# Two expert tables laid side by side, gathered as one row, in a hybrid decoder layer

**Trace summary.** How to read it: one execution, slowest core, us unless ns; L and a number is a source line. 1 busy time by engine, 2 the same in 40 slices (tenths; PEclk the granted TensorE clock), 3 DMA queues, 4 the chain that set the end, 5 groups by cost and what they waited for, 6 DMA issues and landing times.

```text
span 344.6 us, 3143 instructions; the slowest of 8 cores (328.8 to 344.6 us)
## 1 busy us (share of the span) xinstructions
PE 226.4 (66%) x1000; PEld 104.7 (30%) x1000; DVE 169.8 (49%) x465; ACT 90.4 (26%) x208; POOL 158.4 (46%) x150
## 2 busy tenths in 40 slices
PE   6999999999998500571536454645665455655773
PEld 6688993658646300330101010101101110101110
DVE  1878411567314970039972464943444984343501
ACT  3664431475513000040124100211400111400230
POOL 0105080110001787013688873677871478877510
PEclk9899999999999955597675555565555585555599
DMA  6999992999970899907499999999999899999981
GB/s 188 299 333 328 342 313 72 379 289 323 338 257 2 253 308 340 308 11 239 116 319 335 315 338 336 300 312 322 316 338 320 275 304 326 335 319 347 412 345 42
DMA packets 23919, 97.31 MB, mean 282 GB/s; under 512 B 2656, under 2 KB 3168, under 8 KB 22752
## 3 DMA queue, kind: packets, MB, share of 16 engines
q0 software_dynamic: 18432, 67.12, 58.9%
q1 hardware_dynamic: 5472, 30.01, 26.6%
HBM read 96.85 MB, written 0.26 MB: 282 GB/s over the span
## 4 chain that ended last, share of the span: by engine, by line
PE 31%; POOL 15%; issue 14%; DMA 12%; DVE 12%; another core or an unknown queue 11%; ACT 2%; SPq 0%; POOLq 0%; DVEq 0%
POOL v_rows L796 8%; POOL r L796 7%; DMA r<-in_u,expert 7%; DMA v_rows<-in_v,expert 3%; PE ps L323 3%; PE ps L381 3%; PE ps L331 3%; PE ps L332 3%; PE ps L552 2%; PE ps L351 2%; PE ps L398 2%; PE ps L437 2%; DVE r L1011 2%; PE ps L586 2%
## 5 line engine op out<-in xcount | busy, mean ns | idle before, releaser
L586 PE MATMUL ps<-v_rows,rstd_b 128*64 128x512 f32 x256 | 105.4, 923 | 81.4 <-DMA v_rows<-in_v,expert 37.2
L1011 DVE CUSTOM_DVE_ANT_0 r<-r 128x1024 f32<-128x1024 f32 x64 | 78.5, 1227 | 59.0 <-DMA r<-in_u,expert 39.9
L796 POOL DMA_INDIRECT r<-in_u,expert x64 | 71.9, 1124 | 61.2 <-DVE act_in L1011 41.8
L796 POOL DMA_INDIRECT v_rows<-in_v,expert x64 | 67.8, 1060 | 20.0 <-issue 16.2
L586 PEld LDWEIGHTS ps<-v_rows,rstd_b 128*64 128x64 f32 x256 | 19.5, 185 | 167.1 <-issue 121.8
L737 ACT ACTIVATE rstd_b<-tabs,wgt 128x64 f32<-128x64 f32 x64 | 20.2, 343 | 140.8 <-PE ps L586 58.9
L749 POOL TENSOR_TENSOR stat<-stat,half 128x1 f32<-128x1 f32 x3 | 1.7, 555 | 41.3 <-DVE stat L854 41.3
L559 PE MATMUL ps<-small,q_rows 128*128 128x128 f32 x8 | 2.0, 338 | 24.5 <-ACT q_rows L716 24.5
L331 PE MATMUL ps<-x_lo,k_hi 128*128 128x512 f32 (+1 forms) x40 | 15.2, 388 | 0.0
L332 PE MATMUL ps<-x_hi,k_lo 128*128 128x512 f32 (+1 forms) x40 | 15.0, 382 | 0.0
L323 PE MATMUL ps<-x_hi,k_hi 128*128 128x512 f32 (+1 forms) x40 | 11.3, 397 | 2.5 <-ACT x_hi L632 2.5
(11 more groups left out here) (179 smaller groups left out, 332.6 us busy)
## 6 DMA issues: line engine op xcount, KB each, us to landing
r<-in_w_q SPq DMA_DIRECT2D x8, 512.0 KB, 12.4
r<-in_w SPq DMA_DIRECT2D x2, 2048.0 KB, 18.8
r<-in_w_out SPq DMA_DIRECT2D x1, 4096.0 KB, 13.9
r<-in_wq SPq DMA_DIRECT2D x2, 2048.0 KB, 15.4
wq_cd<-in_wq SPq DMA_DIRECT2D x2, 2048.0 KB, 26.7
r<-in_xT SPq DMA_DIRECT2D x8, 256.0 KB, 6.5
k_raw<-in_w_k SPq DMA_DIRECT2D x3, 512.0 KB, 8.1
r<-in_w_v SPq DMA_DIRECT2D x1, 1376.0 KB, 14.3
```

What stands on the lines that cost most here:

```text
L586: mm = pe.matmul(ps[g * OWN:(g + 1) * OWN, MIX_BANK, :], spread[:, n % 4, :], v_rows[:, n % V_RING, g * HALF:(g + 1) * HALF], start=False, ...
L796: pool.indirect_dma_start(rows, None, table, bass.IndirectOffsetOnAxis(ap=expert[:, n // TOPK, n % TOPK:n % TOPK + 1], axis=0)).then_inc(g ...
L1011: dve.tensor_tensor_reduce(products, u_rows[:, n % U_RING, :], h_rep, 1.0, 0.0, ALU.mult, ALU.add, act_in[:, n:n + 1]).then_inc(S["dotted" ...
```

**Starting point.**

| what | value |
|---|---|
| device time, median of 3 runs | 350.41 us (348.7 to 351.89) |
| profiled execution, span of the slowest core | 344.6 us |
| spans of the other cores | 328.8 to 344.5 us |
| PE / DVE / ACT / POOL busy | 226.4 / 169.8 / 90.4 / 158.4 us |
| DMA of the slowest core | 97.31 MB, of which 67.12 MB by the gathers |
| first and last gather issued on that core | 111.5 and 328.0 us |

**Task.**

```
s1, i1 = top_k(s[..., 0, :], 16);  s2, i2 = top_k(s[..., 1, :], 16)
cs, ci = top_k(s1[..., :, None] + s2[..., None, :], 16)      # flattened
eidx = cidx[ci];  gate = softmax(cs)
uc = u[eidx]                                                 # 4096 bytes a row
act = gelu(einsum('cd,ced->ce', h, uc))
vc = v[eidx]
out = einsum('ce,ced->cd', gate * act, vc)
```

**Patch.** The host lays u and v side by side, so one row of 8192 bytes holds both vectors of an expert. One gather per tile brings both into one ring of 9 slots, each of which is free once its tile is mixed. The last four tiles are gathered as half rows, all u parts first and then all v parts, through a table of doubled row numbers (`tail`) that VectorE writes. GELU and weights are formed for two tiles at once instead of four, a batch's weights are formed right behind its last dot product, and the next pair is routed after the fourth dot product of a pair instead of the eighth.

```diff
@@ -47,11 +47,11 @@
 V_WIDTH = (4 * HD, 4 * HD, VALUES, V_COLS)
 SCALE = HD ** -0.5
 TILES = PAIRS * TOPK
-U_RING, V_RING = 8, 10
-V_LAG = 8
+RING = 9
+SPLIT = 4
 WARM_UPS = 12
 OUT_PARTS = 2
-BATCH = 4
+BATCH = 2
 STEPS = 12
 P_RING = 5
 
@@ -119,7 +119,6 @@
     wq_ab = [part(r1, i * KD * 512, KD, 512) for i in range(2)]
     w_q = part(r2, 0, KD, D)
     wo = part(r2, 0, KD, D)
-    u_rows = part(r2, 0, U_RING, D)
     blocks = part(r4, 0, 2, LP, 2 * NB)
     raw_kv = [part(r4, 2 * LP * 2 * NB + i * WRAP, WRAP) for i in range(2)]
     h_rep, hn = part(r4, 0, D), part(r4, D, HALF)
@@ -172,6 +171,7 @@
     ab, ab8, abf = sb("ab", [P, 2, 8], U32), sb("ab8", [P, 2, 8], U32), sb("abf", [P, 2, 8])
     picked = sb("picked", [P, 2, 8])
     expert = sb("expert", [P, PAIRS, TOPK], U32)
+    tail = sb("tail", [P, 2, SPLIT], U32)
     gate, gsum, rgsum = sb("gate", [P, PAIRS, TOPK]), sb("gsum", [P, PAIRS]), sb("rgsum", [P, PAIRS])
     act_in, act_out, wgt = sb("act_in", [P, TILES]), sb("act_out", [P, TILES]), sb("wgt", [P, TILES])
     spread = rstd_b[:, 0:4 * OWN].rearrange("p (s t) -> p s t", s=4)
@@ -184,7 +184,7 @@
         k_landed = sb1("k_raw", [P, 2, KD, P], F32)
         v_hi, v_lo = sb1("v_hi", [P, KD, V_COLS]), sb1("v_lo", [P, KD, V_COLS])
     wq_cd = sb("wq_cd", [P, 2, KD, 512])
-    v_rows = sb("v_rows", [P, V_RING, D])
+    v_rows = sb("v_rows", [P, 10, D])
     hot, q_peer = sb("hot", [P, 16, TOPK]), sb("q_peer", [P, 2, P])
     q_nat, hid = v_rows[:, 0, 0:HALF], v_rows[:, 0, HALF:HALF + CMP_HID]
     hidT = v_rows[:, 0, HALF + CMP_HID:].rearrange("p (h q) -> p h q", h=2)
@@ -195,6 +195,10 @@
     probsT = v_rows[:, 5, :].rearrange("p (s c q) -> p s c q", s=2, c=TT)
     wq = wq_ab + [wq_cd[:, i] for i in range(2)]
     k_raw = [k_landed[:, 0], k_landed[:, 1], t_n[:, :, :].rearrange("p s (k c) -> p (s k) c", c=P)]
+    slots = [r2[:, i * 2 * D:(i + 1) * 2 * D] for i in range(4)]
+    slots += [v_rows[:, 2 * i:2 * i + 2, :].rearrange("p k c -> p (k c)") for i in range(5)]
+    u_part = lambda n: slots[n % RING][:, 0:D]
+    v_part = lambda n: slots[n % RING][:, D:2 * D]
     ps = ctx.enter_context(nc.psum_tensor("ps", [P, 8, 512], F32))
 
 
@@ -202,7 +206,7 @@
         sem(n) for n in ("small_in", "own_in", "tabs_in", "v_in", "w2_in", "wo_in", "keys_in", "gains_in", "out_done"))
     xT_in, k_in, q_in, wq_in = sems("xT_in", KD), sems("k_in", 5), sems("q_in", KD), sems("wq_in", PAIRS)
     w1_in, kc_in = sems("w1_in", 2), sems("kc_in", 2)
-    u_got, v_got = sems("u_got", U_RING), sems("v_got", V_RING)
+    rows_got, u_got, v_got = sems("rows_got", RING), sems("u_got", SPLIT), sems("v_got", SPLIT)
 
     names = ("zeroed kc_high kc_low squared x_high x_low k_high k_low v_high v_low own_squared half_set rstd_set own_summed "
              "own_mean own_rstd own_scaled squares_added squares_summed mean_kept diagonal rstd_spread rstd_kept "
@@ -210,7 +214,7 @@
              "hid_made hid_kept hid_turned hidT_kept comp_made comp_kept t_n_set t_s_set t_c_set "
              "scored shifted expd sink_expd scaled p_turned pT_kept weighed c_scored c_shifted c_expd c_scaled c_turned "
              "cT_kept attended oT_kept out_made res_added h_squared h_summed h_mean h_rstd h_scaled h_turned hT_kept h_spread "
-             "pq_made pq_kept pq_turned pqT_kept s_made best_found routed gated gate_exp gate_sum dotted geluded weights_set "
+             "pq_made pq_kept pq_turned pqT_kept s_made best_found routed tail_set gated gate_exp gate_sum dotted geluded weights_set "
              "spread_set mixed f_squared f_summed f_mean f_rstd f_done dve_own").split()
     S = {n: sem("s_" + n) for n in names}
 
@@ -227,6 +231,20 @@
     PQ_BANK, PQT_BANK, PS_BANK = 1, 2, (6, 4, 3, 5)
     MIX_BANK, F_SUM_BANK = 0, 2
     comp = bank(COMP_BANK)
+
+    def got_u(eng, n):
+
+        if n < TILES - SPLIT:
+            eng.wait_ge(rows_got[n % RING], 16 * (n // RING + 1))
+        else:
+            eng.wait_ge(u_got[n - (TILES - SPLIT)], 16)
+
+    def got_v(eng, n):
+
+        if n < TILES - SPLIT:
+            eng.wait_ge(rows_got[n % RING], 16 * (n // RING + 1))
+        else:
+            eng.wait_ge(v_got[n - (TILES - SPLIT)], 16)
 
     def put_blocks(copy, kv):
 
@@ -581,10 +599,10 @@
             pe.matmul(bank(MIX_BANK), ident, h2, start=True, stop=False)
             for n in range(TILES):
                 pe.wait_ge(S["spread_set"], n + 1)
-                pe.wait_ge(v_got[n % V_RING], 16 * (n // V_RING + 1))
+                got_v(pe, n)
                 for g in range(2):
                     mm = pe.matmul(ps[g * OWN:(g + 1) * OWN, MIX_BANK, :], spread[:, n % 4, :],
-                                   v_rows[:, n % V_RING, g * HALF:(g + 1) * HALF], start=False, stop=(n == TILES - 1))
+                                   v_part(n)[:, g * HALF:(g + 1) * HALF], start=False, stop=(n == TILES - 1))
                 mm.then_inc(S["mixed"], 1)
             pe.wait_ge(S["f_squared"], 1)
             pe.matmul(ps[:, F_SUM_BANK, 0:1], pairsum, stat[:, 8:9], start=True, stop=True).then_inc(S["f_summed"], 1)
@@ -792,32 +810,28 @@
                 distances(j)
             root(S["h_mean"], 4, S["h_rstd"])
 
-            def gather(table, n, rows, got):
-                pool.indirect_dma_start(rows, None, table, bass.IndirectOffsetOnAxis(
-                    ap=expert[:, n // TOPK, n % TOPK:n % TOPK + 1], axis=0)).then_inc(got, 16)
-
-            def gather_u(n):
-                if n >= U_RING:
-                    pool.wait_ge(S["dotted"], n - U_RING + 1)
-                gather(w["u"], n, u_rows[:, n % U_RING, :], u_got[n % U_RING])
-
-            def gather_v(n):
-                if n >= V_RING:
-                    pool.wait_ge(S["mixed"], n - V_RING + 1)
-                gather(w["v"], n, v_rows[:, n % V_RING, :], v_got[n % V_RING])
+            def gather(table, rows, at, got):
+                pool.indirect_dma_start(rows, None, table, bass.IndirectOffsetOnAxis(ap=at, axis=0)).then_inc(got, 16)
+
+            def free_slot(n):
+                if n >= RING:
+                    pool.wait_ge(S["mixed"], n - RING + 1)
 
 
             pool.wait_ge(S["out_made"], 1)
             pool.wait_ge(S["best_found"], 1)
-            gather_u(0)
-            gather_v(0)
-            for n in range(1, TILES + V_LAG):
-                if n < TILES:
-                    if n == 1 or n % (TOPK // 2) == 0:
-                        pool.wait_ge(S["routed"], 2 * n // TOPK + 1)
-                    gather_u(n)
-                if n > V_LAG:
-                    gather_v(n - V_LAG)
+            for n in range(TILES - SPLIT):
+                if n == 1 or (n and n % (TOPK // 2) == 0):
+                    pool.wait_ge(S["routed"], 2 * n // TOPK + 1)
+                free_slot(n)
+                gather(w["uv"], slots[n % RING], expert[:, n // TOPK, n % TOPK:n % TOPK + 1], rows_got[n % RING])
+            halves = w["uv"].rearrange("e (c d) -> (e c) d", c=2)
+            pool.wait_ge(S["tail_set"], 2)
+            for k in range(SPLIT):
+                free_slot(TILES - SPLIT + k)
+                gather(halves, u_part(TILES - SPLIT + k), tail[:, 0, k:k + 1], u_got[k])
+            for k in range(SPLIT):
+                gather(halves, v_part(TILES - SPLIT + k), tail[:, 1, k:k + 1], v_got[k])
             root(S["f_mean"], 8, S["f_rstd"])
 
         @block.vector
@@ -1005,10 +1019,10 @@
 
             def dot(n):
 
-                dve.wait_ge(u_got[n % U_RING], 16 * (n // U_RING + 1))
+                got_u(dve, n)
                 if n:
                     dve.wait_ge(S["dotted"], n)
-                dve.tensor_tensor_reduce(products, u_rows[:, n % U_RING, :], h_rep, 1.0, 0.0, ALU.mult, ALU.add,
+                dve.tensor_tensor_reduce(products, u_part(n), h_rep, 1.0, 0.0, ALU.mult, ALU.add,
                                          act_in[:, n:n + 1]).then_inc(S["dotted"], 1)
 
             def weights(b):
@@ -1110,11 +1124,15 @@
             dve.wait_ge(S["pq_made"], 2)
             for n in range(TILES):
                 dot(n)
-                if n % BATCH == 1 and n >= BATCH:
-                    weights(n // BATCH - 1)
-                if n % TOPK == TOPK // 2 - 1 and n // TOPK + 1 < PAIRS:
+                if n % BATCH == BATCH - 1:
+                    weights(n // BATCH)
+                if n % TOPK == 3 and n // TOPK + 1 < PAIRS:
                     route(n // TOPK + 1)
-            weights(TILES // BATCH - 1)
+                if n == TILES - 2 * TOPK + 3:
+                    dve.wait_ge(S["routed"], 2 * PAIRS)
+                    for c in range(2):
+                        dve.tensor_scalar(tail[:, c, :], expert[:, PAIRS - 1, TOPK - SPLIT:], 2.0, float(c),
+                                          ALU.mult, ALU.add).then_inc(S["tail_set"], 1)
 
             finish_mean(8, S["f_summed"], S["f_mean"])
             dve.wait_ge(S["f_rstd"], 1)
@@ -1162,7 +1180,7 @@
```

(2 more changed lines are left out.)

**Outcome.** Run time went down by 4.3%.

The changed kernel takes 335.31 us (median of 4 runs, 333.96 to 337.41), against 350.31 us before (348.7 to 351.89). The ratio is 0.9569, with a 95% interval of 0.9528 to 0.961. It is 15.0 us faster.

A forecast was written before the change was run, and what follows sets the result against it. The prediction took the gathers' bytes at 328 GB/s to set the pace for about 205 us of the stage, the rest being gaps. Terms -1 - 4 - 2.5 + 3 = -4.5 us gave 346 us, range 335 to 358 us.

The forecast's parts named there:

- The early gap: Transfer gap near 150 us, 9 us at 24 GB/s, while ScalarE's copy stood 26.8 us; predicted 3 us more idle.
- The ring argument: Nine slots hold 9.4 MB against 10.5 MB issued before; no tile is mixed until ScalarE is free, so +3 us.
- the two gaps: Transfer gaps of 9 us near 150 us (24 GB/s) and 8 us from 164 us (112 GB/s), some 14 us lost.
- Longer packets: Gathers in the expert stage: same bytes in half as many packets, estimated 2% bandwidth, 4 us of 205 us saved.
- Fewer issues: GpSimd's gather issues halved, off the path while transfers are backlogged; perhaps 1 us saved.
- Earlier routing: Routing after the fourth dot product readies expert numbers earlier, narrowing the gap from 164 us by 2 to 3 us.
- The rival path: Nine tiles run out at each of three routings, 3 us gap each: 359 us; slower by over 1% had chance 0.23.

**Why the prediction was wrong in size.**

The prediction summed four terms to -4.5 us and named 346 us; the kernel took 335.3 us. The direction was right. Term by term:

- **The early gap was given the wrong sign, and this is the step that failed.** The prediction took ScalarE's standstill at the start of the gathers (26.8 us on the slowest core) as a given length of time, over which a ring of 9.4 MB would run dry 3 us earlier than the 10.5 MB queued before. The standstill was itself an effect of how the gathers are issued, and it shrank: the wait is 11.3 us at most after the change. In place of +3 us stand some -11 us, the distance by which two cores had trailed the other six. **This is the main cause of the measured outcome:** with the long halts gone, every core begins to mix before its transfers have stood idle for long (ScalarE at the first gate, the exponential that has to come before any mixing, by 137.8 us on all cores; before, at 146.7 and 149.6 us on the two late ones), and a 9 us stretch at 24 GB/s became one at 337 GB/s. Three runs show it. With everything changed except that u and v were gathered as two rows of 4096 bytes, the wait was 24.1 us and the kernel took 352.3 us. With that kernel's gathers held back until ScalarE was past the place, it took 342.6 and 343.9 us. And the fully changed kernel with ScalarE kept busy at that place, so that it came to the gate at 147 to 149 us on half the cores, took 347.1 us. The ring argument itself was sound in kind: in that last run the nine slots filled and no byte moved from 146 to 155 us.
- **The slowest core was read as if it stood for all.** Only cores 1 and 3 ended at 344.5 us; the others ended at 328.8 to 334.2 us, with waits of 10.4 us or less at the same place. A look at core 4 would have shown that the two gaps were no property of the schedule, and that 11 us were to be had by whatever freed two cores of their long halts.
- **Longer packets, 2% or 4 us:** right in kind and in size. At a DMA share of 0.99 or more the rate went from 329 to 337 GB/s on average, 2%, or 4.5 us for 67.1 MB. It goes with the rows and not with the order of work: with all of the change but the long rows, the cores at a share of 0.98 or 0.99 moved 321 to 330 GB/s. On a core without halts some 3 us of it arrived: from first gather to end, core 4 before took 218.8 us (332.1 - 113.3), core 2 after 215.5 us (332.1 - 116.6).
- **Fewer issues, 1 us:** nothing speaks against it, and no run separates it. GpSimd issued for 139.7 us before and 62.7 us after, but the transfers were at a share of 0.98 to 1.00 while it did.
- **Earlier routing, 2 to 3 us:** mis-sized. Once there is one ring whose slots come free with the mixing, the order decides whether it runs dry. With long rows and the old order the kernel took 347.2 and 350.5 us, with DMA shares of 0.91 and 0.92 in the steady stretches; the new order is worth some 12 to 15 us there. Put into the kernel before by itself, it cost some 15 us (362.6 us, with 347.9 us for the kernel before beside it). By the waits in its trace, VectorE then stands behind late v rows, which accounts for some 10 us, and halted cores lose more. The prediction treated it as a term that could be added to the others.
- **The rival path**, a gap at each routing while VectorE is held for some 18 us: this happened with the old order, not with the new. Also, 18 us was the halted length of a routing. Where VectorE doesn't halt, it holds the dot products for 9.3 to 10.1 us.

What ends a halt, no record shows; the profile names another core or an unknown queue. In the Trainium skill, the page "Runtime: NRT & Kernel Launch", section "Instruction fetch mechanics", says that each sequencer fetches its instructions in blocks over a DMA queue of its own, mostly hidden. A fetch that stands behind queued gathers could look like these halts, and would not be hidden. The trace gives no sign of it: from 113 to 145 us, while ScalarE of core 3 stood until 140.75 us, all packets of that core (2743, 10.02 MB) were those of the gathers, and the nearest transfers of instructions lie at 112.7 and 146.3 us. So what ends a halt stays open. Open too is whether the length of the rows or the number of the gathers is what shortens it.

On the rate: "DMA: Bandwidth & Descriptors", section "Why small descriptors are slow (HBM only)", in the Trainium skill, gives a fixed overhead of about 3 cycles per packet of 32-byte beats. My estimate from that page for 4096 against 8192 bytes is 2 x 131 / 259, or 1.2%. Measured was about 2% on average (single cores: 327 to 334 against 336 to 337 GB/s), so the measurement decides; whether something besides that overhead is at work, no run shows.

**What to carry to other kernels.**

Look at the spans of all cores before summing up the slowest one: if a few cores are late, find what only they have, since a gap there may be no property of the schedule. A wait whose operands were long ready isn't a constant; ask what queues beside it, and expect a change in the number and length of queued transfers to move it. And treat a ring's size, the moment its slots come free and the order of the work that frees them as one design: here the long rows with the old order, and the new order with the short rows, each gained nothing or lost, and together they gained 15 us. Last, a halt costs only what it lasts beyond the work that is queued: in the kernel before and the changed one, cores that were past it by about 138 us lost next to nothing.

**What the runs showed of the hardware that had not been expected.**

- With indirect gathers of 4096-byte rows queued, ScalarE stood up to 22.6 us, and VectorE 1.5 to 6.3 us at a time in the kernel before, at instructions whose operands were ready. It hit some cores of an execution and spared others of the same program.
- With 8192-byte rows (the changed kernel, the same with the old order of work, and the same with ScalarE delayed), each profiled execution had one such stand on four of its eight cores, always at the same place in ScalarE's program: a wait of 9.1 to 11.3 us, of which some 4.2 us are ordinary. VectorE had none in any of the three.
- Packets of 8192 bytes moved 2% more per busy time than twice as many of 4096 bytes, with all 8 cores gathering scattered rows: 336 to 337 against 327 to 334 GB/s from 170 to 310 us.
- One issue of an indirect gather costs GpSimd the same for either row length: 1124 and 1060 ns on average before, 1104 and 978 ns after.
